# Eight-core hybrid decoder step: opening, loop orders and pooling sums rearranged

**Trace summary.** How to read it: one execution, slowest core, us unless ns; L and a number is a source line. 1 busy time by engine, 2 the same in 40 slices (tenths; PEclk the granted TensorE clock), 3 DMA queues, 4 the chain that set the end, 5 groups by cost and what they waited for, 6 DMA issues and landing times.

```text
span 761.4 us, 11944 instructions; the slowest of 8 cores (757.8 to 761.4 us)
## 1 busy us (share of the span) xinstructions
PE 663.8 (87%) x4397; PEld 324.3 (43%) x4464; DVE 498.4 (65%) x461; ACT 321.7 (42%) x420; POOL 205.6 (27%) x202
## 2 busy tenths in 40 slices
PE   0667549977778897999999999999999999999995
PEld 0334325444343444444444444444444444444442
DVE  4999969789796645776776776777777632222222
ACT  5896546443434534445445444444444111111111
POOL 3843200210202032454354343343333110000000
PEclk9987769999879999999999999999999999999999
DMA  8945981492564620364434433113110543333210
GB/s 252 330 107 159 163 258 30 134 220 94 152 159 140 170 83 28 60 107 84 84 56 83 84 56 56 29 29 55 29 28 1 201 146 110 111 110 114 87 73 31
DMA packets 35225, 81.97 MB, mean 108 GB/s; under 512 B 4960, under 2 KB 15056, under 8 KB 35136
## 3 DMA queue, kind: packets, MB, share of 16 engines
q1 hardware_dynamic: 26592, 61.11, 24.8%
q0 software_dynamic: 8576, 20.09, 15.8%
HBM read 79.12 MB, written 22.96 MB: 134 GB/s over the span
## 4 chain that ended last, share of the span: by engine, by line
PE 74%; DVE 12%; issue 5%; DMA 5%; ACT 2%; POOL 1%; SPq 1%; DVEq 0%; ACTq 0%; POOLq 0%
PE ps L775 40%; PE ps L814 21%; PE ps L631 6%; PE ps L560 3%; DMA um<-sb_uJ 2%; DMA sb_x1b<-x 1%; DMA sb_u<-um 1%; PE ps L619 1%; DVE sb_x L1212 1%; DVE sb_hM L1244 1%; DVE sb_pt L1147 1%; PE ps L542 1%; DVE sb_tB L1271 1%; DVE sb_Gp L1155 1%; DVE sb_pt L1187 1%
## 5 line engine op out<-in xcount | busy, mean ns | idle before, releaser
L775 PE MATMUL ps<-sb_h,sb_w_up 128*128 128x512 bf16 x1372 | 312.6, 379 | 6.0 <-DVE sb_cvt L1236 3.8
L1035 ACT ACTIVATE sb_cvt<-ps,sb_vecs 128x1024 f32<-128x1024 f32 (+1 forms) x88 | 106.0, 1204 | 167.1 <-PE ps L777 90.5
L1234 DVE SCALAR_TENSOR_TENSOR sb_cvt<-ps,sb_vecs,sb_cvt 128x1023 f32<-128x1023 f32 (+1 forms) x88 | 112.8, 1282 | 84.2 <-ACT sb_cvt L1035 84.2
L775 PEld LDWEIGHTS ps<-sb_h,sb_w_up 128*128 128x128 bf16 x1408 | 112.7, 97 | 129.3 <-issue 5.0
L1509 POOL TENSOR_TENSOR sb_actT<-sb_cvt 128x1024 bf16<-128x1024 f32 (+1 forms) x44 | 103.5, 2353 | 205.9 <-DVE sb_cvt L1236 186.1
L814 PE MATMUL ps<-sb_w_dn,sb_actT 128*128 128x512 bf16 x689 | 151.2, 379 | 0.9 <-issue 0.2
L1236 DVE SCALAR_TENSOR_TENSOR sb_cvt<-ps,sb_vecs,sb_cvt 128x1022 f32<-128x1022 f32 x88 | 112.8, 1282 | 9.2
L814 PEld LDWEIGHTS ps<-sb_w_dn,sb_actT 128*128 128x128 bf16 x704 | 68.7, 98 | 83.2 <-issue 0.4
L1417 POOL TENSOR_SCALAR sb_stae<-sb_stat 128x1 f32<-128x1 f32 (+2 forms) x43 | 16.5, 383 | 314.0 <-ACT sb_yo L1070 143.0
L1070 ACT ACTIVATE sb_yo<-sb_xd 128x1024 f32<-128x1024 f32 (+1 forms) x17 | 18.0, 1057 | 129.9 <-DVE sb_xd L1403 129.9
L1403 DVE TENSOR_TENSOR sb_xd<-sb_xd,ps 128x1024 f32<-128x1024 f32 (+1 forms) x17 | 20.7, 1220 | 64.5 <-PE ps L814 64.5
(11 more groups left out here) (218 smaller groups left out, 605.5 us busy)
## 6 DMA issues: line engine op xcount, KB each, us to landing
sb_x<-x SPq DMA_DIRECT2D x22, 512.0 KB, 9.7
sb_w_up<-w_up POOLq DMA_DIRECT2D x22, 512.0 KB, 6.4
x<-sb_x SPq DMA_DIRECT2D x16, 512.0 KB, 3.5
sb_xd<-x SPq DMA_DIRECT2D x16, 512.0 KB, 4.0
y<-sb_yo SPq DMA_DIRECT2D x16, 512.0 KB, 2.9
sb_w_dn<-w_down POOLq DMA_DIRECT2D x22, 256.0 KB, 7.8
sb_stg<-w_in SPq DMA_DIRECT2D x8, 512.0 KB, 13.9
sb_x1b<-x SPq DMA_DIRECT2D x6, 512.0 KB, 8.5
```

The lines of the kernel that those rows point to most:

```text
L775: ins = e.matmul(o[:, i * 512:(i + 1) * 512], lhsT=w, rhs=h2[2 * u + i][:, k, 0:512], start=(k == 0), stop=(k == 7))
L1035: e.activation(out=cvt[:, n % 2, gv, 0:1024 - c0], in_=bank(2 * pair(h), 2)[:, c0:1024], func=AF.Identity, scale=cw(ch, 2), bias=cb(ch)).t ...
L1234: STT(out=c1, in0=p1, scalar=cw(ch, 1), in1=c1, op0=ALU.mult, op1=ALU.add).then_inc(o.up(s_v))
```

**Old kernel.**

| | before |
|---|---|
| median of 3 runs (lowest to highest) | 762.62 us (762.59 to 763.06) |
| profiled execution: its own time / span of the slowest core | 762.51 us / 761.4 us |
| busy share of the span: PE, DVE, ACT, POOL | 87%, 65%, 42%, 27% |
| 60 to 80 us: PE, DVE busy; granted clock; DMA share | 17.85, 18.72 us; 0.88; 0.58 |
| 80 to 100 us | 7.25, 18.89 us; 0.64; 1.03 |
| 100 to 120 us | 14.66, 13.45 us; 0.77; 0.59 |
| 160 to 180 us | 14.80, 19.38 us; 0.91; 0.77 |
| 200 to 220 us | 11.17, 17.48 us; 0.74; 0.74 |
| 350 to 600 us | 248.31, 179.21 us; 1.00; 0.29 |
| SyncE issues: `um` of block 1 / loads of `x2` / `sb_u<-um` | from 73.53 / from 79.72 / 95.56 us |
| GpSimd issues the load of `w_out` (2048 KB, 28.8 us to land) | 75.80 us |
| SyncE issues: `ym` of block 0 / `sb_yg<-ym` (3.7 us to land) | 98.27 for 7.76 us / 109.78 us |

**Computes.**

```python
# x: (8, 2048, 1024) prompt and (128, 1, 1024) samples
h = _rmsnorm(x, norm_mix_g)
proj = h @ w_in
u, v = proj[..., :D_S5], proj[..., D_S5:]             # 512 + 512 channels
# S5 head: diagonal complex state, 32 groups x 64 states, 16 channels a group
bu = einsum('gph,nlgh->nlgp', b_bar, u);  h = scan(h[t] = a_bar * h[t-1] + bu[t])
y = real(C h) + d_skip * u
y = gelu(y);  y = y * sigmoid(y @ w_glu)
# pooling head: trailing windows 2/4/8/16, one for each group of 128 channels
pooled = windowed_sum(v, w) / min(pos, w) - v
out = (pooled @ w_pool) * pool_scale
x = x + concat([y, out]) @ w_out
h = _rmsnorm(x, norm_ffn_g)
seq = concat([buf, h @ w_up]);  conv = conv_b + sum(conv_w[k] * seq[:, k:k + l] for k in range(3))
x = x + (gelu(conv[..., :D_FF]) * conv[..., D_FF:]) @ w_down
y = _rmsnorm(x, norm_final_g)
```

**Modification.**

- ScalarE takes the sines of the powers after the first of the four squares of `x` instead of after all four; the magnitude `tabsv` of the table angles is made by ScalarE (Abs) and no longer by VectorE, and GpSimd computes the table angles before its first reciprocal roots.
- SyncE issues `u_in(1)`, `y_out(0)` and `y_in(0)` before the four loads of `x2`; `w_out` comes in two halves, one when the `k` matmuls are done, the other after `u_in(1)` has landed.
- `pool_sums` computes the windowed sums by a recurrence, `S[t] = S[t-1] + v[t] - v[t-w]` (three scans of 512, a carry `wsum` between blocks), instead of four doubling additions; `pool_sums(0)` stands ahead of the sum `KB`.
- The lists of all engines inside a pass are reordered: `from_states(b)` and `gelu_y(b)` before the out projections, `gated` before the combination (block 3) or before the scans (block 2) instead of after them, parts of `xadd` between the steps of the scan in pass 3, `y_out`/`y_in` before most stores of `x2`, the samples' gate earlier in pass 2, the transposes of the second norm before the gate in pass 3.

```diff
@@ table of the PSUM ring (follows the TensorE list) @@
+        if b == last:
+            turns_tr2(b - 2)
         turns_four("gl", b - 1, s_mix)
         if b < last:
             turns_in(b + 1, range(4, 8))
+        if b == 2:
+            turn(("gl", "s"), s_sth, 1, 2)
...
-        if b >= 2:
+        if 2 <= b < last:
             turns_tr2(b - 2)
@@ SyncE @@
         u_out(1)
+        u_in(1)
+        y_out(0)
+        y_in(0)
+        x1_load(16)
         e.wait_ge(s_pw, 1)
         e.wait_ge(s_rd, 1)
         for t in range(4):
             x2_load(0, t)
-        u_in(1)
         e.dma_start(out=g2B[:], in_=g2b_d).then_inc(s_g2b, 16)
...
-        y_out(0)
-        y_in(0)
-        x1_load(16)
...
-            for t in range(3):
-                x2_store(b - 1, t)
-            y_out(b)
-            x2_store(b - 1, 3)
-            y_in(b)
+            if b < last:
+                y_out(b)
+                x2_store(b - 1, 0)
+                y_in(b)
+                for t in range(1, 4):
+                    x2_store(b - 1, t)
+            else:
+                for t in range(4):
+                    x2_store(b - 1, t)
+                y_out(b)
+                y_in(b)
@@ TensorE @@
-        for t in range(4):
-            norm1_tr(1, t)
+        norm1_tr(1, 0)
+        norm1_tr(1, 1)
         chunk_states(0)
-        in_proj(1, range(8))
+        norm1_tr(1, 2)
+        norm1_tr(1, 3)
+        in_proj(1, range(4))
         within_chunks(0)
-        for t in range(4):
-            norm1_tr(2, t)
+        in_proj(1, range(4, 8))
+        norm1_tr(2, 0)
+        norm1_tr(2, 1)
+        from_states(0)
+        norm1_tr(2, 2)
+        norm1_tr(2, 3)
         pool_map(0)
-        from_states(0)
...
+            if b == last:
+                norm2_tr(b - 2)
             gate_proj(b - 1)
...
-            if b >= 2:
+            if 2 <= b < last:
                 norm2_tr(b - 2)
...
                 norm1_tr(b + 2, 1)
+            if b < last:
+                from_states(b)
             out_proj(b - 1, 0)
...
-            from_states(b)
             out_proj(b - 1, 3)
             pool_map(b)
+            if b == last:
+                from_states(b)
@@ ScalarE @@
-        for n in range(4):
-            square1(n)
+        square1(0)
         e.wait_ge(s_ang, 1)
         e.wait_ge(s_vecs, 16)
         e.activation(out=sin9[:], in_=red9[:], func=AF.Sin).then_inc(s_sin)
         e.activation(out=cos9[:], in_=abs9[:], func=AF.Sin, scale=-1.0, bias=V(V_HP)).then_inc(s_sin)
+        for n in range(1, 4):
+            square1(n)
...
-        e.wait_ge(s_ang, 2)
+        e.wait_ge(s_ptab, 6)
+        e.activation(out=tabsv[:], in_=tred[:], func=AF.Abs).then_inc(s_tav)
         e.activation(out=tabs[:], in_=tred[:], func=AF.Sin).then_inc(s_sin)
+        e.wait_ge(s_tav, 1)
...
         normed1(11)
+        gelu_y(0)
         evac_tr1(2, 2)
         evac_tr1(2, 3)
         evac_pool(0)
         square1(SAMP1)
-        gelu_y(0)
...
+            if b < last:
+                gelu_y(b)
             square2(b - 1, 0)
             square2(b - 1, 1)
-            gelu_y(b)
             square2(b - 1, 2)
             evac_pool(b)
+            if b == last:
+                gelu_y(b)
@@ VectorE @@
-            if i == 0:
-
-                e.wait_ge(s_ptab, 6)
-                STT(out=tabsv[:], in0=tred[:], scalar=-1.0, in1=tred[:], op0=ALU.mult, op1=ALU.max).then_inc(o.up(s_ang))
-                e.wait_ge(s_v, o.n[s_v])
-            else:
-                e.wait_ge(*o.last)
+            e.wait_ge(*o.last)
...
-            TT(out=T1[:, :, 1:528], in0=v_sb[:, :, 1:528], in1=v_sb[:, :, 0:527], op=ALU.add).then_inc(o.up(s_v))
-            e.wait_ge(*o.last)
-            TT(out=T2[:, :, 3:528], in0=T1[:, 1:4, 3:528], in1=T1[:, 1:4, 1:526], op=ALU.add).then_inc(o.up(s_v))
-            e.wait_ge(*o.last)
-            TT(out=T1[:, 2:4, 7:528], in0=T2[:, 1:3, 7:528], in1=T2[:, 1:3, 3:524], op=ALU.add).then_inc(o.up(s_v))
-            e.wait_ge(*o.last)
-            TT(out=T2[:, 2, 15:528], in0=T1[:, 3, 15:528], in1=T1[:, 3, 7:520], op=ALU.add).then_inc(o.up(s_v))
+            TT(out=T1[:, 0, 16:528], in0=v_sb[:, 0, 16:528], in1=v_sb[:, 0, 15:527], op=ALU.add).then_inc(o.up(s_v))
+
+            for g in range(1, 4):
+                w = WINDOWS[g]
+                e.tensor_tensor_scan(out=T1[:, g, 16:528], data0=v_sb[:, g, 16:528], data1=v_sb[:, g, 16 - w:528 - w],
+                                     initial=0.0 if b == 0 else wsum[:, g:g + 1], op0=ALU.add, op1=ALU.subtract).then_inc(o.up(s_v))
+            e.wait_ge(*o.last)
+            e.tensor_copy(out=wsum[:], in_=T1[:, :, 527]).then_inc(o.up(s_v))
...
+        e.tensor_copy(out=PW[:, 1, :], in_=PI[:, 1, :]).then_inc(o.up(s_pw))
+        e.wait_ge(s_zero, 5)
+        pool_sums(0)
 
         e.wait_ge(s_kmm, 1)
...
-            e.wait_ge(*o.last)
+            if b == 3:
+                gated(b - 1)
+            e.wait_ge(s_in, b + 1)
+            e.wait_ge(s_v, o.n[s_v])
             TT(out=A1, in0=A1, in1=B1, op=ALU.add).then_inc(o.up(s_v))
...
+            if b == 2:
+                gated(b - 1)
...
-                gated(b - 1)
-            e.wait_ge(*o.last)
+            if b == 1:
+                gated(0)
+            if b == 3:
+                xadd(b - 1, 0)
+                xadd(b - 1, 1)
+            e.wait_ge(s_scan, o.n[s_scan])
...
+            if b == 3:
+                xadd(b - 1, 2)
...
                 xadd(b - 1, 0)
-            if b < last:
                 pool_sums(b + 1)
-            if b > 1:
+                xadd(b - 1, 1)
+                normed2(b - 1, 0)
+                xadd(b - 1, 2)
+            if b == 2:
...
                 xadd(b - 1, 0)
-            xadd(b - 1, 1)
-            normed2(b - 1, 0)
-            xadd(b - 1, 2)
+                xadd(b - 1, 1)
+                pool_sums(b + 1)
+                xadd(b - 1, 2)
+                normed2(b - 1, 0)
@@ GpSimd @@
         e.wait_ge(s_zero, 1)
-        inv1(0, 2)
-        inv1(2, 2)
...
         e.wait_ge(s_ptab, 6)
+        inv1(0, 2)
+        inv1(2, 2)
...
+        e.wait_ge(s_kmm, 1)
+        e.dma_start(out=w_out[:, 0:4, :], in_=k3(w_out_d)[:, 0:4, :]).then_inc(s_wout, 16)
...
+        halo(1)
         e.wait_ge(s_t8m, 1)
-        e.wait_ge(s_kmm, 1)
-        e.dma_start(out=w_out[:], in_=k3(w_out_d)).then_inc(s_wout, 16)
-        halo(1)
+        e.wait_ge(s_u8, 32)
+        e.dma_start(out=w_out[:, 4:8, :], in_=k3(w_out_d)[:, 4:8, :]).then_inc(s_wout, 16)
```

More of the change, by code:

```diff
@@ L151, in build_program @@
     T1 = sb("T1", [128, 4, 16 + BT], F32, W_)
-    T2 = sb("T2", [128, 3, 16 + BT], F32, W_ + 8448)
     pt1 = sb("pt1", [128, NQ, T8, 16], F32, W_)
@@ L166, in build_program @@
     ygS = sb("ygS", [128, 4, NS], BF16, o_); o_ += 128
+    thS = sb("thS", [128, 4, NS], F32, o_)
     psS = sb("psS", [128, 4, NS], F32, o_); o_ += 256
@@ L170, in build_program @@
     PW = sb("PW", [128, 2, NQ], F32, o_); o_ += 128
+    wsum = sb("wsum", [128, 4], F32, o_); o_ += 32
     assert o_ <= BG + 89792
@@ L245, in build_program @@
     s_ex, s_sin, s_wic, s_sq1, s_xn1, s_te1, s_iev, s_bst, s_kev = (sem(n) for n in ("ex", "sin", "wic", "sq1", "xn1", "te1", "iev", "bst", "kev"))
-    s_sq2, s_te2, s_pev, s_yg, s_th, s_cz = (sem(n) for n in ("sq2", "te2", "pev", "yg", "th", "cz"))
+    s_sq2, s_te2, s_pev, s_yg, s_th, s_cz, s_tav = (sem(n) for n in ("sq2", "te2", "pev", "yg", "th", "cz", "tav"))
     s_sie, s_syg, s_sth, s_sqs = sem("sie"), sem("syg"), sem("sth"), sem("sqs")
@@ L335, in build_program @@
             turn(("pm", "s"), s_smp, 1)
-        if b == 2:
-            turn(("gl", "s"), s_smx, 1, 2)
         if b == 3:
@@ L414, in y_in @@
             if b == 0:
-                e.wait_ge(s_sq1, t1(last, 0))
+                e.wait_ge(s_sq1, SAMP1)
             else:
@@ L623, in out_proj @@
             if t == 0:
-                e.wait_ge(s_wout, 16)
+                e.wait_ge(s_wout, 32)
                 e.wait_ge(s_mix, 4 * b + 4)
@@ L692, in _ @@
                 in_proj(b + 1, range(4, 8))
-            if b >= 2:
+            if b == 2:
+                e.wait_ge(s_syg, 1)
+                take(("gl", "s"), 2)
+                for m in range(4):
+                    for k in range(4):
+                        ins = e.matmul(rb(("gl", "s"))[:, m * NS:(m + 1) * NS], lhsT=w_glu[:, k, m * 128:(m + 1) * 128], rhs=ygS[:, k, :], start=(k == 0), stop=(k == 3))
+                ins.then_inc(s_sgl)
+            if 2 <= b < last:
                 norm2_tr(b - 2)
@@ L742, in _ @@
                 ins.then_inc(s_spm)
[L743 to L749, removed]
             if b == 3:
@@ L826, in square1 @@
                 e.wait_ge(s_sq1, n - 1)
-            if n < t1(last, 0):
+            if n < SAMP1:
                 junk = yg[:].rearrange("p j k c -> p (j k c)")[0:r, D * (n % 2):D * (n % 2) + D]
             else:
-                junk = sqj[:, n % 2, :]
+                junk = sqj[0:r, n % 2, :]
```

(56 more changed lines are left out.)

**Estimate beforehand.** VectorE and the DRAM passages were taken to bound the kernel up to 248 us, then TensorE. Terms 14 - 2 + 3.6 + 2 - 1.5 gave about 16 us, so 746.5 us, between 739 and 755 us.

**Effect.** Run time went down by 0.61%.

| | before | after the change |
|---|---|---|
| median of 20 runs | 762.84 us | 758.71 us |
| after / before | | 0.9939, 95% interval 0.9920 to 0.9958 |
| profiled execution: its own time / span of the slowest core | 762.51 / 761.4 us | 758.65 / 757.6 us |
| spans of the eight cores | 757.8 to 761.4 us | 749.7 to 757.6 us |

The kernel became faster, but by about 4 us; 746.5 us with a lower bound of 739 and an upper of 755 us had been forecast. The eight cores no longer agree: 3.6 us lay between the fastest and the slowest before, 7.9 us after. The metric is the slowest one, here core 3. In some executions of the kernel before and of changed kernels the cores of a die, or a pair of them, show a lower granted clock and the time is more than 1.5% above the fastest; the medians hold these executions, the ratios and intervals leave them out.

What follows compares the result with a forecast made beforehand.

Steps and rivals of the forecast that it cites:

- The largest term, 14 us at the start of pass 1: Opening: with loads held back, block 1's u lands near 87 us; VectorE starts pass 1 near 93, not 107.17 us.
- The rest of that term: Before pass 1: block 0's GELU, near 91 us, and block 1's sums set the start, near 93 us.
- Block 0's scan: Opening: the scan gains 3.7 us plus the recurrence's saving; its states are ready 5 to 6 us sooner, near 86 us.
- "Takes back 1 to 3 us" for block 0's y: Block 0's y passage returns near 104 us, later than the scan would like, and takes back 1 to 3 us.
- The sines: Opening: VectorE loses its 2.64 us idle for sines and about 1.1 us of table magnitude; C8 ends 3.7 us sooner.
- The recurrence: Pooling sums on VectorE: three scans of 512 and one addition take 4.3 against 6.1 us, saving 1.8 us a block.
- The passes: Passes 1 to 3: two recurrences save 3.6 us, earlier gates and out projections perhaps 2; 1.5 us is subtracted.
- The way to the other side: Passes 2 and 3: early gates wait for y, some 8 us each; TensorE eats the opening's gain: 765 us; slower 0.04.

Runs made afterwards that it cites:

- the late half alone: The kernel after the change with only the second half of w_out moved behind the read of block 0's y: median 761.01 us, ratio 0.9959.

**Why the prediction was wrong by 12 us.**

**The outcome and its cause.** The kernel went from 762.84 to 758.71 us. What carries the gain is the recurrence in the pooling sums: with the four doubling additions put back and all else as changed, the kernel took 763.48 us, 1.0002 of before. What keeps the gain from being larger are two waits that the change itself put into the opening, one behind the other; with both taken away four executions took 752.7, 753.1, 759.2 and 774.8 us, the two longer ones with a lower TensorE clock on a pair of cores.

**The largest term, 14 us at the start of pass 1: wrong.** The prediction took it that once block 1's u passes DRAM unhindered, VectorE starts pass 1 (the pass of the loop that runs the scan of block 1) near 93 instead of 107.17 us. The passage did get faster, much as estimated (8 us from the issue of the last write to its landing and 4 us for the read; on the slowest core about 7 and 4.4 us): its read was issued at 90.5 us on the slowest core instead of 95.6 us, and at 85.3 us on the fastest. But on the slowest core pass 1 started at 107.63 us. The step that failed is that the prediction followed only the DMA and VectorE, and never walked the new TensorE list for what stands before chunk_states(1). That list has within_chunks(0), the first user of T8m (the map within a chunk of 8 tokens), between the halves of in_proj(1); TensorE waited 7.6 us there on the slowest core, and in the kernel before at most 0.4 us. With in_proj(1) put back in one piece, pass 1 started at 97.4 to 99.0 us on all cores. That a clear way alone is worth little, the kernel before shows with only the two passages and the loads beside them rearranged: 762.27 us, 0.9983 of before.

**The rest of that term was too large by 4 to 6 us.** Even with in_proj(1) in one piece and the roots first, pass 1 starts at 97 to 99 us, not at 93. The GELU came when it was forecast (near 91 us; it began at 90.0 to 91.6 us). It takes 2.1 us itself; behind it ScalarE copies two transposes (2.0 us), then TensorE ends its pooling map, and then VectorE makes the pooled values of block 1 (2.5 us), which wait for that map. Pass 1 follows them at once. The sum left all this out.

**Block 0's scan: sooner as forecast, its states not.** The scan was to give its states 5 to 6 us sooner, near 86 us. It began 5.6 us sooner, at 66.27 instead of 71.83 us, but the states came at 89.7 instead of 91.6 us on the slowest core. In its new place the scan's work lies beside GpSimd's copy of T8m (3.6 us), and a VectorE product of 1.2 us took 4.89 us. On the slowest core before, the same copy lay beside products that read PSUM, and none was longer than 1.2 us.

**"Takes back 1 to 3 us" for block 0's y: wrong size, and the more important point.** With in_proj(1) in one piece and the roots first, pass 1 started at 97 to 99 us on all cores, and the kernel still took 757.9 us. The second half of w_out, moved out of u's way, ran beside y's writes; on four cores y was read at 105 instead of 100 us, TensorE stood 4.1 to 5.0 us before gate_proj(0), and since in_proj(2) and out_proj(0) are behind that in its list, VectorE lost 4 to 6 us by pass 2. With that half asked for after y, and the first wait removed as well, the up projection began at 234.4 to 237.8 us on the six cores whose clock was undisturbed by then, and TensorE waited before gate_proj(0) on none. With only that half moved, and the T8m wait left in, pass 1 still began as late as 107.6 us.

**The sines: the product behind them was forecast 2.64 us sooner and ended 3.2 us later.** The sines themselves came 0.9 us sooner. The product that uses them began at 19.25 us, before at 18.20, and took 2.59 instead of 0.44 us: it no longer waited for the sines, but VectorE was late. GpSimd's table angles were moved ahead of its roots, to the time of VectorE's first small operations: the 272-element one that took 0.30 us took 1.88 us, and the large product that follows started at 14.92 instead of 11.14 us. The table magnitude did leave VectorE, and its chain to C8 ended at 57.6 instead of 60.9 us, 3.2 us sooner (forecast 3.7). That this came near is luck: the magnitude is 1.1 us of it, and the other 2 us are VectorE's operations between 25 and 36 us, which were longer before, when GpSimd's table angles still ran beside them (to 29.1 instead of 22.7 us). The same move delayed the first roots from 16.5 to 24.1 us and block 0's in_proj from 30.3 to 34.4 us, which the prediction did not see at all. Roots put first again started in_proj(0) at 29.3 to 30.2 us.

**The recurrence: right, and right in size.** Three scans of 512, an addition and a small copy take 4.3 to 4.5 us from the first start to the last end, where the four additions took 6.4 us (forecast 4.3 and 6.1, the latter without the pauses between them). The Trainium skill, "DVE: opcode table, instruction layouts, handler registers and perf-mode slots", section 6, says that the built-in scan runs at half throughput; the trace agrees, a scan of 1040 takes 2.33 us and a product of 1024 takes 1.22 us. It pays here because the doubling touches 2108 + 1575 + 1042 + 513 elements a partition and the recurrence 4 x 512.

**The passes: right in sum, in part by luck.** Forecast were 3.6 us for two recurrences, 2 us for the new orders and 1.5 us lost, so 4.1 us. From pass 1 to the up projection the cores took 139.8 to 142.4 us before and 136.4 to 138.6 us after, close to 3.6 us and nothing else: the two other terms, which no run shows, cancelled out.

**The way to the other side** that was named, gates ahead of the scans waiting for y in passes 2 and 3, did not happen: in both passes `gated` follows the operation before it without a pause of note. The wait on y is in pass 1, on TensorE. The other half of that way, the opening's gain eaten on TensorE, did come, by the wait for T8m.

Left open is why some cores fall to the later of the two timings in an execution. With in_proj(1) in one piece and the roots first, the read of block 1's u was issued at 83.5 to 85.0 us on four cores and at 87.2 to 87.8 us on the other four, and all four late ones had VectorE's sum `KB` at 62.1 to 62.3 us instead of 60.0 to 60.9 us. No run isolates what sets those 1.5 us.

**What to carry to other kernels.**

Before a passage is given a clear way, walk every in-order list for what else stands between the freed event and the engine that is to profit, and price the second latest, not only the latest. A load moved out of the way of one transfer lands on the next one; ask which list stands behind that. Spread over the cores is a cost by itself: the metric is the slowest, so a race between two engines that is lost on some cores takes the whole gain.

**What the runs showed of the hardware that was not expected.**

**GpSimd and VectorE hold each other up for whole operations.** A GpSimd operation on two columns takes 0.22 us beside VectorE products that read one input from PSUM and 1.86 us beside a VectorE scan of two SBUF inputs, ending as the scan ends; a VectorE product of 1.22 us takes 4.89 us beside a GpSimd copy of 3.61 us. The Trainium skill, "SBUF — State Buffer", section "SBUF: two separate sides", describes a port pair that the two share by an exclusive lock, held for the whole instruction when VectorE has two SBUF inputs. The traces agree for these long operations; beside a GpSimd operation on two columns (0.71 us at 69.44 us on core 1) a VectorE product of two SBUF inputs took its usual 1.23 us. On the slowest core the effect turned 3.8 us of lateness into 8.7 us.

**TensorE's granted clock can stay low on a pair of cores.** Stretches of 20 us of one execution of the kernel with both waits removed, core 2 (busy us of each engine, then granted clock, DMA share, GB/s):

```profile
100.00:120.00 20.00, 19.66 (x127) 9.32 (x128) 19.48 (x22) 12.04 (x21) 6.50 (x8) 0.77 0.82 222
...
140.00:160.00 20.00, 17.91 (x219) 8.76 (x221) 14.54 (x27) 7.40 (x14) 4.98 (x10) 0.81 0.80 201
```

and core 6:

```profile
100.00:120.00 20.00, 18.15 (x146) 9.13 (x144) 19.48 (x22) 12.96 (x23) 4.65 (x6) 1.00 0.91 232
...
140.00:160.00 20.00, 17.89 (x230) 9.54 (x229) 17.37 (x24) 8.43 (x15) 2.76 (x5) 1.00 0.98 232
```

TensorE is as busy on both, but core 2 is granted 0.77 to 0.81 where core 6 has the full 2.4 GHz, and so is its neighbour core 3 (0.81 from 100 to 160 us). Core 2 came to the up projection at 245.9 us, core 6 at 235.0 us. It is not bound to these passes: in the same execution cores 0 and 1 had 0.81 from 720 to 740 us, at the end of the down projection, and took 520.1 and 518.9 us from the up projection on, where core 5 took 513.6 us. An average below 0.945 over a whole execution, by which the kernel before never showed it in 45 executions and the changed ones did in 9 of 64, misses such a short stretch. By that count it was seen with in_proj(1) whole (3 of 8), with the late half of w_out (5 of 12) and after the change (1 of 16), and in none of the 28 others of changed kernels. What brings it on was not tested. With in_proj(1) whole, and with the late half alone, the executions in the ratio had a median of 759.6 and 758.6 us, the even ones of 757.7 and 757.1 us.
